# GLA readout moved behind the barrier and onto GpSimd in a one-layer hybrid decoder

## The chip, the cores and the metric

One core of a Trainium2 chip runs the whole step. Its engines are TensorE (PE; PEld is its weight load), VectorE (DVE), ScalarE (ACT), GpSimd (POOL) and SyncE (SP), which issues the DMAs; each works through its own queue in order, and they wait for each other by semaphores. The time is the device time of one execution in microseconds.

## The reference

The prompt has 2048 tokens of width 1024, and there are 8 sample sequences of 8 tokens each. One layer does, cut to what matters here:

```python
z = rmsnorm(x) @ w_in                  # q, k, v, indexer, and the GLA group
score = sum_h iw * relu(iq . ik)       # indexer scores, then top 256 keys per query
a_o = softmax attention over the picked keys
g_o, S = gla_chunked(gq, gk, gv, log_a, s0)
# gla_readout, the part that the change moves:
y = o * lax.rsqrt(jnp.mean(o * o, axis=-1, keepdims=True) + RMS_EPS) * g
g_o = y * jax.nn.silu(r)
x = x + concat(a_o, g_o) @ w_out
x = x + swiglu(rmsnorm(x))
```

## The kernel before

The prompt is worked in 8 blocks of 256 tokens (block 0 also carries the 64 sample tokens through the projections, block 1 does their attention). A list of steps, `PLAN`, is written out by `plan()`, and every engine walks the same list and does its own part of each step, so the list sets the order on all queues. In block b the steps are:

- `PR` and `P`: norm and input projections, with the GLA group's steps among them (`E1` to `E5`, `GA`, `GC`). `w.oT` (four heads by 256 tokens, 128x1024 in f32) holds the GLA output, `w.gr` its gate.
- `O`: output projection of block b-1, which reads `mixA` and `mixG` (the attention's and the GLA's share, as two f16 halves).
- `GD1`: ACT squares `oT` into `o2`; PE sums it over the head with a product of ones (L1059); ACT scales, then takes Ln and Exp(-0.5 x) for the root `oroot` and raises `g_root`.
- `U`, the first four (`HEAD_USES`): gate and up products of block b-1. ACT evacuates them (L1403, L1404, L1406), POOL makes silu times up and its f16 halves (L2089 to L2098), every second step.
- `GD2`: ACT takes the tanh of `gr` and scales it (`g_tanh`); DVE does a Newton step on the root (four passes), multiplies `oT` by it, makes `gr` the silu, multiplies, casts to the high half in `mixG` and subtracts for the low half: nine passes of 128x1024.
- `BAR`: a barrier of PE, ACT, DVE and POOL. It is there because the scores overwrite what the projections left in the tile `T`.
- The attention of block b, with the remaining `U` and most `D` products (down projection) of block b-1 dealt in between by weights (`interleaved`). First the scores, `I` (b, chunk of 512 keys, head), two query tiles each: PE's product into one of four banks, ACT's relu (L1432), DVE's sum over heads into the score row (L1892, L1896). PE runs at most four tiles ahead of ACT and ACT four ahead of DVE. Then `DIAG` (POOL masks the diagonal), `K` (32 rounds of a binary search for the 256th score, DVE counting one tile and ACT the other), `KE` (the picking), and 16 attention units `A`.

In block 0 there is nothing to score; it goes from its barrier straight to the units. The functions that the diff touches:

Of the kernel before, what the change touches and what calls it, by code (L numbers as in the profile page):

```python
# [11 lines left out]
ALU = mybir.AluOpType  # L12
# [132 lines left out]
def p_cols(b):  # L145
    return WIDE if b == 0 else TOK
# [10 lines left out]
def o_uses(b):  # L157
    return [[t] for t in range(KT)] if b == 1 else [[t, t + 1] for t in range(0, KT, 2)]
# [17 lines left out]
HEAD_USES = 4  # L176
# [7 lines left out]
def attention_steps(b, dense):  # L184

    out = []
    if b == 1:
        out += [(("LD", b, n), 5.0) for n in range(DB + 3)]
        out.append((("IS0", b), 5.0))
        out += [(("IS", b, s), 1.5) for s in range(DB)]  # L190
        out.append((("IS9", b), 1.0))
        out += [(("KS", b, r), 1.3) for r in range(ROUNDS_S)]
        out.append((("AS0", b), 4.0))
        out += [(("AS", b, s), 5.0) for s in range(DB)]
        out.append((("AS9", b), 1.0))
        out.append((("BAR", b), 0.5))
    i0, i1 = tiles_of(b)
    keys = 128 * (i1 + 1)
    if b:
        for c, (k0, kn) in enumerate(score_chunks(i1)):  # L200
            for h in range(HEADS):
                out.append((("I", b, c, h), 0.5 * kn / 512))
    out.append((("DIAG", b), 0.5))
    if b:
        out += [(("K", b, r), keys / 960.0 + 1.2) for r in range(ROUNDS)]
        out += [(("KE", b, i0, part), 1.7 * keys / 960.0) for part in range(KEEP_PARTS)]
    out.append((("A0", b), 1.0))
    left = max(0.0, sum(w for _, w in dense) - sum(w for _, w in out))
    for n in range(UNITS):
        parts = groups(tiles_of(b)[n // HEADS])  # L210
        for g in range(parts):
            out.append((("A", b, n, g), left / UNITS / parts))
        if b and n < KEEP_PARTS:
            out.append((("KE", b, i1, n), 0.0))
        if n == 9 and b + 1 < NBLK:
            out.append((("XP", b + 1), 0.0))
        if n == 12 and b + 1 < NBLK:
            out.append((("PQ", b + 1), 0.0))
    out.append((("AE", b), 1.0))
    return out  # L220
# [24 lines left out]
def plan():  # L245
    steps = [("START", 0), ("PQ", 0)]
    for b in range(NBLK):
        if b >= 2:
            steps += [("D", b - 2, dt) for dt in range(KT - D_TAIL, KT)]
        if b:  # L250
            steps.append(("BAR", b))
        steps.append(("PR", b))
        if b:
            uses = [("O", b - 1, k) for k in range(len(o_uses(b - 1)))]
            half = len(uses) // 2
            if b >= 2:
                steps += [("YS", b - 2)] + uses[:half] + [("YR", b - 2)] + uses[half:]
            else:
                steps += uses
            steps.append(("XF", b - 1))  # L260
        after = E_NARROW if b else E_WIDE
        for k in range(len(p_uses(b))):
            steps.append(("P", b, k))
            if b == 0 and k < 4:
                steps += [("B", 0, 2 * k), ("B", 0, 2 * k + 1)]
            for what in after.get(k, []):
                if what[0] == "F":
                    if b:
                        steps.append((what, b - 1))
                elif what in ("GC0", "GC1"):  # L270
                    steps.append(("GC", b, int(what[2])))
                elif what[:3] == "GSN":
                    steps.append(("GSN", b, int(what[3])))
                else:
                    steps.append((what, b))
        dense = []
        if b:
            u, d = dense_steps(b - 1)
            head = [s for s, _ in u[:HEAD_USES]]
            steps += [("GD1", b)] + head[:2] + [("GD2", b)] + head[2:]  # L280
            dense = u[HEAD_USES:] + d[:KT - D_TAIL]
        steps.append(("BAR", b))
        steps += interleaved(attention_steps(b, dense), dense)
    b = NBLK - 1
    steps += [("D", b - 1, dt) for dt in range(KT - D_TAIL, KT)] + [("XF", b), ("BAR", b)]
    for k in range(len(o_uses(b))):
        steps += [("O", b, k)] + ([("OS", b, k - 1)] if k else [])
    steps += [("OS", b, len(o_uses(b)) - 1), ("FR", b)]
    u, d = ([s for s, _ in part] for part in dense_steps(b))
    steps += u[:4] + [("YS", b - 1)] + u[4:6] + [("YR", b - 1)] + u[6:]  # L290
    for dt in range(KT):
        steps += [d[dt]] + ([("DS", b, dt - 1)] if dt else [])
    return steps + [("DS", b, KT - 1), ("YR", b)]
# [58 lines left out]
def last_product(kind, b, k):  # L352
    at = AT[kind, b, k]
    return tiles_in(at)[-1] + 1
# [40 lines left out]
def layer(nc, a):  # L395
    with ExitStack() as ctx:
# [119 lines left out]
        def views(b):  # L516
            return narrow if b else wide
# [62 lines left out]
        def S(name):  # L580
            if name not in sems:
                sems[name] = ctx.enter_context(nc.semaphore(name))
            return sems[name]
# [899 lines left out]
        def _(dve):  # L1483
            v = nc.vector

            def newton(ms, r, tmp, out, up=1.0):
                v.tensor_tensor(tmp, r, r, ALU.mult)
                dve.drain()
                v.tensor_tensor(tmp, tmp, ms, ALU.mult)
                dve.drain()  # L1490
                v.tensor_scalar(tmp, tmp, -0.5 * up, 1.5 * up, ALU.mult, ALU.add)
                dve.drain()
                v.tensor_tensor(out, tmp, r, ALU.mult)
                dve.drain()
# [146 lines left out]
            for at, step in enumerate(PLAN):  # L1641
# [222 lines left out]
                    last.then_inc(S("gs_new"), 1)  # L1864
                if kind == "GD2":
                    w = views(b)
                    NT = p_cols(b)
                    high, low = (mixG[:, half, :, 0:NT] for half in range(2))
                    dve.wait_ge(S("g_root"), b + 1)

                    newton(w.o2, w.oroot, w.tmp, w.oroot, 0.5 * M_UP)
                    v.tensor_tensor(w.oT, w.oT, w.oroot, ALU.mult)
                    dve.wait_ge(S("g_tanh"), b + 1)
                    v.scalar_tensor_tensor(w.gr, w.tg, 1.0, w.gr, ALU.add, ALU.mult)
                    if b:
                        dve.wait_ge(S("products"), last_product("O", b - 1, len(o_uses(b - 1)) - 1))
                    dve.drain()
                    v.tensor_tensor(w.oT, w.oT, w.gr, ALU.mult)
                    dve.drain()
                    v.tensor_copy(high, w.oT)  # L1880
                    dve.drain()
                    v.tensor_tensor(low, w.oT, high, ALU.subtract)
                if kind == "I":
                    c, h = step[2:4]
                    for i in tiles_of(b):
# [12 lines left out]
                if kind == "K":  # L1898
                    r = step[2]
                    m = ROUNDS * (b - 1) + r  # L1900
                    if r == 0:
                        dve.wait_ge(S("i_diag"), 2 * b)
                        v.memset(tries[:, 0:2], 0).then_inc(S("k_tried"), 1)
                        dve.drain()
                    count(row_of(2 * b), tries[:, 0:1].bitcast(F32), ALU.is_ge, -float(TOPK), reach[:, 0:1])
                    dve.wait_ge(S("k_signs"), m + 1)
                    last = turn_back(r)
                    if r + 1 < ROUNDS:
                        last.then_inc(S("k_tried"), 1)
                    dve.drain()  # L1910
# [80 lines left out]
        def _(pool):  # L1991
            g = nc.gpsimd

            def folded(t, NT):

                for rows in (4, 2, 1):
                    last = g.tensor_tensor(t[:, 0:rows * NT], t[:, 0:rows * NT], t[:, rows * NT:2 * rows * NT], ALU.add)
                    if rows > 1:
                        pool.drain()
                return last  # L2000
# [9 lines left out]
            for at, step in enumerate(PLAN):  # L2010
# [58 lines left out]
                if kind == "GSN":  # L2069
                    s = step[2]  # L2070
                    if s >= 2:
                        pool.wait_ge(S("gs_u"), s - 1)
                    if s == 0:
                        for k, ts in enumerate(p_uses(0)):
                            if any(TILES[u][0] == "gv" for u in ts):
                                wait_evacuated(pool, "P", 0, k)
                    g.tensor_scalar(gvz[0:NS, s % 2, :], wide.gv[0:NS, 2, :], cst[0:NS, C_ROW + s:C_ROW + s + 1],
                                    None, ALU.mult).then_inc(S("gs_gvz"), 1)
                if kind == "U" and step[2] % 2 == 1:
                    NT = f_cols(b)  # L2080
                    half, fs = u_uses(b)[step[2]]
# [145 lines left out]
```

## Time and profile before

| | us |
|---|---|
| median of 3 executions | 3894.35 |
| lowest, highest | 3879.74, 3899.37 |
| the profiled execution | 3899.37 |
| its span, first to last instruction | 3897.5 |

The profiled execution is the slowest of the three, 0.13% above the median; 1.9 us of it lie outside the span. Its mean granted TensorE clock is 0.907. The page shows, in 40 equal slices of the span (97.4 us each), how full each engine is in tenths and what clock TensorE was granted:

```profile
PE   5948777548878888878897888967889788996798
DVE  3645536555574355742577355864478734787400
ACT  2343432433363324522274324733256433664321
POOL 0111331012244212412232112411133111330051
PEclk9869888759989999889998999999999899998999
```

PE is high but not full, and DVE's tenths rise and fall with the stages of a block. POOL is the emptiest engine. A line of the timeline reads: start, duration, engine, line of the kernel, operation, what is written and read, shape, and in brackets how long the engine stood idle and what released it. "DVEq" or "POOLq" as the releaser is an engine's queue, at a barrier its arrival there.

### The profile page before, as it was taken

Reading aid. Unit: us, or ns where it says so; the run is one execution under the profiler, and the core shown is the slowest. Engines: PE = TensorE matmul, PEld = TensorE weight load, DVE = VectorE, ACT = ScalarE, POOL = GpSimd, SP = SyncE. Lnnn points to the kernel's source line nnn. Section 1 sums busy time; section 2 is a strip of 40 time slices with the busy share of each in tenths; the row PEclk is TensorE's granted clock in tenths of the full one; section 3 lists DMA queues with packets and bytes.
Section 4 is the critical chain, followed back from the end, with each engine's and each line's share of the span. In section 5 each row is a group of like instructions: output and inputs, shape, how many; then the busy total and the mean of one; then the engine's idle time right before and its main releaser. Section 6 shows DMA issues by size and latency. Waiting matters only on the chain.

```text
span 3897.5 us, 70741 instructions
## 1 busy us (share of the span) xinstructions
PE 3132.6 (80%) x27830; PEld 2485.9 (64%) x27830; DVE 2123.6 (54%) x4380; ACT 1572.7 (40%) x2666; POOL 923.0 (24%) x881
## 2 busy tenths in 40 slices
PE   5948777548878888878897888967889788996798
PEld 3737655337556676667776676856767567684687
DVE  3645536555574355742577355864478734787400
ACT  2343432433363324522274324733256433664321
POOL 0111331012244212412232112411133111330051
PEclk9869888759989999889998999999999899998999
DMA  4417565105355443424443253512435034360254
GB/s 131 153 59 247 167 198 180 51 25 197 118 163 187 153 165 123 138 86 153 142 139 99 94 173 103 188 57 95 162 113 178 27 118 152 114 195 1 87 196 151
DMA packets 200605, 514.40 MB, mean 132 GB/s; under 512 B 20258, under 2 KB 79474, under 8 KB 200146
## 3 DMA queue, kind: packets, MB, share of 16 engines
q1 hardware_dynamic: 200274, 509.88, 40.0%
q8 instruction: 220, 3.60, 0.4%
q14 instruction: 111, 0.91, 0.1%
HBM read 443.67 MB, written 66.15 MB: 131 GB/s over the span
## 4 chain that ended last, share of the span: by engine, by line
PE 25%; issue 23%; DVE 10%; POOLq 8%; ACT 7%; POOL 3%; DVEq 2%; DMA 1%; ACTq 1%; SPq 0%
PE bank L800 7%; PE bank L801 6%; PE bank L802 6%; PE bank L840 2%; ACT T L1463 2%; DVE T L1606 2%; POOLq L2092 2%; POOLq L2095 2%; POOLq L2090 2%; POOL FR L2098 1%; DMA FR<-in_xT 1%; ACT T L1213 1%; DVE T L1594 1%; POOLq L2097 1%; ACT T L1204 1%
## 5 line engine op out<-in xcount | busy, mean ns | idle before, releaser
L800 PE MATMUL bank<-FR,ring 128*128 128x256 f16 (+1 forms) x3872 | 1091.7, 282 | 58.8 <-ACT ev L1406 18.9
L801 PE MATMUL bank<-FR,ring 128*128 128x256 f16 (+1 forms) x3872 | 1090.7, 282 | 0.0
L802 PE MATMUL bank<-FR,ring 128*128 128x256 f16 (+1 forms) x3872 | 1089.5, 281 | 0.0
L800 PE MATMUL bank<-T,ring 128*128 128x256 f16 (+3 forms) x1632 | 468.3, 287 | 120.7 <-DVE kT L1745 54.7
L800 PEld LDWEIGHTS bank<-FR,ring 128*128 128x128 f16 x3872 | 386.6, 100 | 137.2 <-ACT ev L1406 23.4
L801 PE MATMUL bank<-T,ring 128*128 128x256 f16 (+3 forms) x1632 | 467.7, 287 | 0.0
L802 PE MATMUL bank<-T,ring 128*128 128x256 f16 (+3 forms) x1632 | 466.8, 286 | 0.0
L801 PEld LDWEIGHTS bank<-FR,ring 128*128 128x128 f16 x3872 | 386.4, 100 | 66.6
L802 PEld LDWEIGHTS bank<-FR,ring 128*128 128x128 f16 x3872 | 386.4, 100 | 66.0
L1463 ACT ACTIVATE T<-T,tries 128x512 f16<-128x512 f32 (+6 forms) x224 | 305.0, 1361 | 144.5 <-DVE tries L1532 127.1
L1538 DVE TENSOR_SCALAR_CACHE_REDUCE T<-T,tries 128x384 f16<-128x384 f32 (+10 forms) x245 | 347.8, 1419 | 24.6
L1606 DVE SCALAR_TENSOR_TENSOR T<-bank,T 128x512 f16<-128x512 f32 (+3 forms) x320 | 191.7, 608 | 239.5 <-ACT T L1213 237.4
L2089 POOL TENSOR_TENSOR ev<-ev 128x512 f32<-128x512 f32 (+1 forms) x99 | 124.0, 1252 | 711.8 <-ACT ev L1404 711.4
L827 PE MATMUL bank<-kT,q 128*128 128x256 f16 (+3 forms) x384 | 137.1, 358 | 187.2 <-DVE mx L1594 166.7
L840 PE MATMUL bank<-cst,T 128*128 128x128 f32 x1088 | 208.2, 314 | 88.5 <-ACT T L1204 87.7
L800 PEld LDWEIGHTS bank<-T,ring 128*128 128x128 f16 (+1 forms) x1632 | 165.7, 102 | 166.0 <-DVE kT L1745 57.1
L1213 ACT ACTIVATE T<-bank 128x512 f16<-128x512 f32 (+3 forms) x320 | 169.2, 533 | 250.2 <-PE bank L840 249.1
L1594 DVE CUSTOM_DVE_ANT_0 T<-bank,T 128x256 f32<-128x256 f32 (+3 forms) x384 | 196.3, 531 | 130.8 <-PE bank L829 74.9
L840 PEld LDWEIGHTS bank<-cst,T 128*128 128x128 f32 x1088 | 143.8, 160 | 143.7 <-ACT T L1204 133.5
L800 PE MATMUL bank<-vtok,T 128*128 128x64 f16 x1088 | 147.7, 206 | 96.1 <-DVE T L1606 94.9
L2103 POOL TENSOR_TENSOR FR<-FR,ev 128x256 f32<-128x256 f32 (+1 forms) x56 | 44.5, 794 | 711.3 <-ACT ev L1415 711.3
L1204 ACT ACTIVATE T<-T,nmax 128x128 f32<-128x128 f32 (+15 forms) x128 | 153.6, 1200 | 140.5 <-DVE nmax L1599 140.2
(317 smaller groups left out, 6426.3 us busy)
## 6 DMA issues: line engine op xcount, KB each, us to landing
ring<-halves_kept SPq DMA_DIRECT2D x605, 512.0 KB, 3.5
halves_kept<-ring SPq DMA_DIRECT2D x93, 512.0 KB, 5.3
ring<-halves_kept SPq DMA_DIRECT2D x52, 384.0 KB, 3.5
kT<-in_w_gu SPq DMA_DIRECT2D x33, 512.0 KB, 6.4
kT<-in_w_in SPq DMA_DIRECT2D x18, 512.0 KB, 6.2
ikT<-in_w_gu SPq DMA_DIRECT2D x17, 512.0 KB, 6.4
T<-in_xT SPq DMA_DIRECT2D x8, 1024.0 KB, 7.2
FR<-in_xT SPq DMA_DIRECT2D x8, 1024.0 KB, 10.1
```

The costliest lines, as they stand in the source:

```text
L800: mm(o, lhs[0], rhs[0], start=first, stop=False)
L801: mm(o, lhs[0], rhs[1], start=False, stop=False)
L802: return mm(o, lhs[1], rhs[0], start=False, stop=last)
L827: mm(bank[2 + n % 2][:, 0:kn], q[:, h, cq:cq + 128], kT[:, h // 4, 0, k0:k0 + kn], start=True, stop=False)
L840: last = nc.tensor.transpose(bank[4 + n % 2][:, 128 * (t % 4):128 * (t % 4) + 128], lg[:, u % 2, 128 * t:128 * t + 128], ident)
L1204: A(lg[:, u % 2, 0:128 * (i + 1)], lg[:, u % 2, 0:128 * (i + 1)], ACT.Exp, bias=nmax[:, u % 2:u % 2 + 1], accum_out=den[:, u % 4:u % 4 + 1 ...
L1213: A(pT[:, m % 3, 0, 0:w, :], bank[4 + n % 2][:, 0:128 * w].rearrange("p (t n) -> p t n", n=128), ACT.Copy, scale=P_UP).then_inc(S("a_pTh"), 1)
L1463: A(signs[:, 0:keys], row_of(i), ACT.Sign, scale=-1.0, bias=tries[:, 1:2].bitcast(F32), accum_out=reach[:, 2:3])
L1538: v.tensor_scalar(marks[:, 0:keys], view, cand, start, over, ALU.add, accum_out=into)
L1594: v.tensor_tensor_reduce(lg[:, u % 2, k0:k0 + kn], bank[2 + n % 2][:, 0:kn], m, 1.0 / Q_SCALE, OUTSIDE, ALU.add, ALU.max, mx[:, u % 2, c:c ...
L1606: v.scalar_tensor_tensor(pT[:, m % 3, 1, 0:w, :], bank[4 + n % 2][:, 0:128 * w].rearrange("p (t n) -> p t n", n=128), P_UP, pT[:, m % 3, 0 ...
L2089: g.tensor_tensor(x, x, y, ALU.mult)
```

## The change

Three things. In `attention_steps` of blocks 2 to 7, `GD1` is put behind the second score step and `GD2` behind the fifth, with weight 0 (so that the dealing of U and D products stays as it was); blocks 0 and 1 keep both ahead of their barrier, block 1 behind its four U steps. Of DVE's nine passes of GD2, eight go to POOL, which gets a `newton` of its own; DVE keeps the pass that makes the silu and raises `g_silu`, for which POOL waits. And DVE's first search round waits for POOL's last pass (`g_read`), since the search's `marks` overlay `oT`.

```diff
@@ attention_steps
+    n = 0
     if b:
         for c, (k0, kn) in enumerate(score_chunks(i1)):
             for h in range(HEADS):
+                if b > 1 and n in (2, 5):
+                    out.append((("GD1" if n == 2 else "GD2", b), 0.0))
                 out.append((("I", b, c, h), 0.5 * kn / 512))
+                n += 1
@@ plan
-            head = [s for s, _ in u[:HEAD_USES]]
-            steps += [("GD1", b)] + head[:2] + [("GD2", b)] + head[2:]
+            steps += [s for s, _ in u[:HEAD_USES]]
             dense = u[HEAD_USES:] + d[:KT - D_TAIL]
+        if b == 1:
+            steps += [("GD1", b), ("GD2", b)]
         steps.append(("BAR", b))
@@ vector
                 if kind == "GD2":
                     w = views(b)
-                    NT = p_cols(b)
-                    high, low = (mixG[:, half, :, 0:NT] for half in range(2))
-                    dve.wait_ge(S("g_root"), b + 1)
-
-                    newton(w.o2, w.oroot, w.tmp, w.oroot, 0.5 * M_UP)
-                    v.tensor_tensor(w.oT, w.oT, w.oroot, ALU.mult)
                     dve.wait_ge(S("g_tanh"), b + 1)
-                    v.scalar_tensor_tensor(w.gr, w.tg, 1.0, w.gr, ALU.add, ALU.mult)
-                    if b:
-                        dve.wait_ge(S("products"), last_product("O", b - 1, len(o_uses(b - 1)) - 1))
-                    dve.drain()
-                    v.tensor_tensor(w.oT, w.oT, w.gr, ALU.mult)
-                    dve.drain()
-                    v.tensor_copy(high, w.oT)
-                    dve.drain()
-                    v.tensor_tensor(low, w.oT, high, ALU.subtract)
+                    v.scalar_tensor_tensor(w.gr, w.tg, 1.0, w.gr, ALU.add, ALU.mult).then_inc(S("g_silu"), 1)
@@ vector, K, first round
+                        dve.wait_ge(S("g_read"), b + 1)
@@ gpsimd
+            def newton(ms, r, tmp, out, up=1.0):
+                g.tensor_tensor(tmp, r, r, ALU.mult)
+                pool.drain()
+                g.tensor_tensor(tmp, tmp, ms, ALU.mult)
+                pool.drain()
+                g.tensor_scalar(tmp, tmp, -0.5 * up, 1.5 * up, ALU.mult, ALU.add)
+                pool.drain()
+                g.tensor_tensor(out, tmp, r, ALU.mult)
+                pool.drain()
...
+                if kind == "GD2":
+                    w = views(b)
+                    NT = p_cols(b)
+                    pool.wait_ge(S("g_root"), b + 1)
+                    high, low = (mixG[:, half, :, 0:NT] for half in range(2))
+
+                    newton(w.o2, w.oroot, w.tmp, w.oroot, 0.5 * M_UP)
+                    g.tensor_tensor(w.oT, w.oT, w.oroot, ALU.mult)
+                    pool.drain()
+                    pool.wait_ge(S("g_silu"), b + 1)
+                    g.tensor_tensor(w.oT, w.oT, w.gr, ALU.mult)
+                    if b:
+                        pool.wait_ge(S("products"), last_product("O", b - 1, len(o_uses(b - 1)) - 1))
+                    pool.drain()
+                    g.tensor_copy(high, w.oT)
+                    pool.drain()
+                    g.tensor_tensor(low, w.oT, high, ALU.subtract).then_inc(S("g_read"), 1)
```

On ACT in block 3 before, behind the last projection: the square, the scale, Ln and Exp with their table loads, the evacuation of U0 and U1 (L1403 to L1406), then tanh and copy. U2 and U3 and, behind the barrier, twelve relus follow.

```order
L1351 ACTIVATE T<-T 128x1024
L1358 ACTIVATE T<-bank,cst 128x512 x2
L1361 ACT_TABLE_LOAD
L1361 ACTIVATE T<-T 128x1024
L1363 ACT_TABLE_LOAD
L1363 ACTIVATE T<-T 128x1024
L1403 ACTIVATE ev<-bank 128x512
L1404 ACTIVATE ev<-bank 128x512
L1406 ACTIVATE ev<-bank 128x512
L1367 ACTIVATE T<-T 128x1024
L1368 ACTIVATE T<-T,gates 128x1024
```

On ACT in block 3 now, from the evacuation of U3 (L1411) over the barrier; L1437 is the relu of the scores, L1356 the square, L1366 and L1368 the root, L1372 and L1373 tanh and copy.

```order
L1411 ACTIVATE ev<-bank 128x512
L1437 ACTIVATE T<-bank 128x512 x4
L1356 ACTIVATE T<-T 128x1024
L1363 ACTIVATE T<-bank,cst 128x512 x2
L1366 ACT_TABLE_LOAD
L1366 ACTIVATE T<-T 128x1024
L1368 ACT_TABLE_LOAD
L1368 ACTIVATE T<-T 128x1024
L1437 ACTIVATE T<-bank 128x512 x6
L1372 ACTIVATE T<-T 128x1024
L1373 ACTIVATE T<-T,gates 128x1024
L1437 ACTIVATE T<-bank 128x512 x2
```

GD1 has moved from ahead of U0 to between the fourth and fifth relu, GD2's part to between the tenth and eleventh. The count of table loads is the same.

On POOL in block 3 now, behind the last pass for U3 (L2118) and over the barrier; L1988 to L1994 are the Newton step, L2109 and L2111 the first passes for U4. Before, the passes for U4 followed those for U3 directly.

```order
L2118 TENSOR_TENSOR FR<-ev,FR 128x2x256
L1988 TENSOR_TENSOR T<-T 128x1024
L1990 TENSOR_TENSOR T<-T 128x1024
L1992 TENSOR_SCALAR T<-T 128x1024
L1994 TENSOR_TENSOR T<-T 128x1024
L2089 TENSOR_TENSOR T<-T 128x1024
L2092 TENSOR_TENSOR T<-T 128x1024
L2096 CAST mixG<-T 128x4x256
L2098 TENSOR_TENSOR mixG<-T,mixG 128x4x256
L2109 TENSOR_TENSOR ev<-ev 128x512
L2111 TENSOR_TENSOR ev<-ev 128x512
```

Eight passes of 128x1024 have come onto POOL's queue between its work for U3 and for U4, beside DVE's score passes.

## Rows read from the trace of the kernel before

**Rows 1.** The page: busy us (share of the span) and instructions of each engine.
```profile
PE 3132.6 (80%) x27830; PEld 2485.9 (64%) x27830; DVE 2123.6 (54%) x4380; ACT 1572.7 (40%) x2666; POOL 923.0 (24%) x881
```

**Rows 2.** Block 7: us; PE, PEld, DVE, ACT, POOL busy (x); PEclk; DMA; GB/s.
```profile
3298.00:3328.00 30.00, 23.47 (x202) 20.50 (x203) 15.70 (x9) 12.81 (x16) 15.06 (x10) 0.97 0.49 165
3328.00:3384.00 56.00, 52.42 (x300) 26.95 (x299) 43.37 (x64) 37.25 (x69) 5.85 (x5) 0.95 0.17 57
3384.00:3492.00 108.00, 107.58 (x986) 96.16 (x985) 93.88 (x163) 87.75 (x122) 48.20 (x46) 1.00 0.61 198
```

**Rows 3.** Timeline, PE after the search of block 7; [idle before <- releaser].
```profile
3524.41 0.61 PE L827 MATMUL bank<-kT,q 128*128 128x512 f16 x1 [4.94 <-DVE mx L1594]
```

**Rows 4.** Timeline, PE in block 3: sums, first U product, first score.
```profile
1480.49 1.99 PE L1059 MATMUL bank<-T,cst 128*128 128x256 f32 x8 [1.82 <-ACT T L1351]
...
1482.32 0.27 PE L800 MATMUL bank<-FR,ring 128*128 128x256 f16 x1
...
1508.32 0.58 PE L1095 MATMUL bank<-ikT,iq 128*128 128x512 f16 x1 [4.88 <-POOLq L589]
```

**Rows 5.** Timeline, POOL and DVE in block 3, ahead of the barrier.
```profile
1504.15 1.81 POOL L2094 TENSOR_TENSOR ev<-ev 128x512 f32<-128x512 f32 x1 [1.16 <-ACT ev L1406]
1506.10 0.61 POOL L2096 CAST FR<-ev 128x512 f16<-128x512 f32 x1
1506.85 1.15 POOL L2098 TENSOR_TENSOR FR<-ev,FR 128x512 f16<-128x512 f32 x1
...
1488.62 1.23 DVE L1487 TENSOR_TENSOR T<-T 128x1024 f32<-128x1024 f32 x1 [13.93 <-ACT T L1363]
1489.92 2.13 DVE L1489 TENSOR_TENSOR T<-T 128x1024 f32<-128x1024 f32 x1
```

**Rows 6.** Timeline, ACT in block 3: GD1, then the fifth relu of the scores.
```profile
1479.38 1.06 ACT L1351 ACTIVATE T<-T 128x1024 f32<-128x1024 f32 x1
...
1487.53 1.06 ACT L1363 ACTIVATE T<-T 128x1024 f32<-128x1024 f32 x1
...
1512.78 0.60 ACT L1432 ACTIVATE T<-bank 128x512 f32<-128x512 f32 x1 [0.26 <-PE bank L1096]
```

**Rows 7.** Granted TensorE clock (PEclk, before the DMA share) in two stretches.
```profile
1507.00:1512.30 5.30, 3.98 (x10) 1.46 (x11) 1.57 (x3) 2.16 (x4) 1.01 (x1) 0.50 0.01 3
1480.00:1482.50 2.50, 2.01 (x10) 1.70 (x11) 0.00 (x0) 0.43 (x1) 0.00 (x0) 1.00 0.50 192
```

**Rows 8.** POOL's groups by line and shape: busy us, mean ns.
```profile
L1997 POOL TENSOR_TENSOR FR<-FR 128x1024 f32<-128x1024 f32 x11 | 26.1, 2374 | 70.6 <-ACT FR L1423 49.4 <-ACT FR L1418 21.2
L2077 POOL TENSOR_SCALAR FR<-FR,cst 64x512 f32<-64x512 f32 x8 | 13.0, 1632 | 51.0 <-PE bank L1047 50.6 <-issue 0.4
```

**Rows 9.** Timeline, scores: DVE and POOL after U4 in block 3, DVE alone in block 7.
```profile
1523.22 4.46 DVE L1896 SCALAR_TENSOR_TENSOR T<-T,iw 128x512 f32<-128x512 f32 x4 [4.23 <-ACT T L1432]
1522.87 1.27 POOL L2089 TENSOR_TENSOR ev<-ev 128x512 f32<-128x512 f32 x1 [14.86 <-ACT ev L1404]
1524.28 1.53 POOL L2091 TENSOR_TENSOR ev<-ev 128x512 f32<-128x512 f32 x1
...
3347.63 9.35 DVE L1896 SCALAR_TENSOR_TENSOR T<-T,iw 128x512 f32<-128x512 f32 x14
```

**Rows 10.** Timeline: barriers of blocks 2, 1, 0, with what is computed from there.
```profile
1041.07 0.59 PE L1095 MATMUL bank<-ikT,iq 128*128 128x512 f16 x1 [9.99 <-DVEq L589]
1051.76 6.31 DVE L1896 SCALAR_TENSOR_TENSOR T<-T,iw 128x512 f32<-128x512 f32 x8 [2.71 <-ACT T L1432]
1062.93 3.99 DVE L1896 SCALAR_TENSOR_TENSOR T<-T,iw 128x128 f32<-128x128 f32 x8 [2.43 <-ACT T L1432]
...
447.92 0.37 PE L800 MATMUL bank<-FR,ring 128*128 128x256 f16 x1 [13.95 <-DVEq L589]
...
214.68 1.27 ACT L1363 ACTIVATE T<-T 128x1280 f32<-128x1280 f32 x1
230.72 0.27 PE L827 MATMUL bank<-kT,q 128*128 128x128 f16 x1 [18.57 <-DVEq L589]
```
## The prediction

> **What bounds the kernel now.** I read the page's busy shares first, then one late block by stretches, then the four engines' timelines around the fork in the attention of that block. No engine is full over the span: PE 80%, DVE 54%, ACT 40%, POOL 24% [rows 1]. Stretch by stretch in block 7 [rows 2]: up to the barrier PE is busy 23.5 of 30 us; in the index scores (the I steps) PE shows 52.4 of 56 us, but much of it at a low rate, waiting for banks; in the 32 rounds of the search (K) PE is full for 108 us while DVE and ACT are busy 94 and 88. So a block is a row of stages, each behind a barrier or a chain through DVE, and what a stage loses is lost unless the next one has slack. At the end of the search PE waits 4.94 us for DVE [rows 3], so it is the DVE chain that ends last there, and what delays DVE before the search delays the block. Blocks 3 to 7 repeat the same pattern around the change, so I work out block 3 (scores from 1508 us) and count it five times.
>
> **What the change does in blocks 2 to 7.** Three moves: the sum of squares and its roots on ACT and PE (GD1) go from ahead of the barrier to behind the second I step; the readout arithmetic (GD2) goes behind the fifth; and eight of its nine passes go from DVE to POOL, one (with `w.gr`) stays on DVE.
>
> *Gain ahead of the barrier.* PE now stands 1.82 us for ACT's square, then does the ones products, and U0 starts at 1482.32 [rows 4]; without that it starts where the projections end, 1478.67 (1480.49 less 1.82): 3.7 us earlier. The barrier is released by POOL, which ends the last group of U at 1506.85 + 1.15 = 1508.00, and PE starts 0.32 us later after 4.88 us of waiting [rows 4, 5]. The releaser is POOL, not DVE, so DVE's nine passes of GD2 are hidden under U0 to U3 today and removing them as such gives nothing, but for what they do to POOL: its product next to them takes 1.81 us, alone 1.27 [rows 5]. Gain 3.7 + 0.5 = 4.3 us per block (rounded up).
>
> *Hold of ACT by GD1.* From the start of the square to the end of the last root it is 1479.38 to 1487.53 + 1.06 = 9.2 us, all one chain: square, PE's sums, scale, table load, Ln, table load, Exp [rows 6]. The two loads stay two. Before, PE ran U0 beneath it. Now it stands between the relus of the second and third I step; PE can only fill the three score banks that are free and then stands, and DVE gets nothing. The fifth relu starts 0.26 us after the fourth has ended now [rows 6]. The clock adds to it: the granted clock is 0.50 just after the barrier wait and 1.00 where the sums run today [rows 7]. Eight products in 1.99 us at the high level cost up to 1.7 more at the low one; I take half, 0.8. Hold 10.0 us (9.2 to 10.9).
>
> *GD2 on POOL, alone.* Five two-input passes of 128x1024 at 2.37, a subtraction to f16 at twice 1.15 less the fixed part, 2.1, the cast from 0.61 for half the size, 1.05, seven gaps of 0.14 [rows 5, 8]. A one-input TENSOR_SCALAR of this size isn't in the trace: the cast gives 1.1, the row of L2077 (1.63 us for half the size and half the partitions) gives 3.1. I take 1.1, the row with all partitions and no per-partition operand. Sum 17.1 us, up to 19.1. POOL has nothing else to do before U4's group, so by itself this is free except in blocks 0 to 2.
>
> *What it does to DVE.* An I step on DVE reads relu and score row, both in SBUF. Next to POOL's work such passes stretch: the 128x1024 pass takes 1.23 alone and 2.13 beside POOL's; four score passes take 4.46 us beside two POOL passes of 1.27 and 1.53, where fourteen alone take 9.35, 0.67 each [rows 5, 9]. So each POOL pass of 1.27 costs DVE (4.46 - 2.67)/2 = 0.9 us: they take turns, and DVE stands for all of POOL's pass but 0.37 us. For GD2: five times 2.0, the cast and TENSOR_SCALAR 0.7 each, the subtraction 1.7: 13.1 us, less 0.5 for a first pass that finds DVE idle: 12.6 us. POOL waits in turn for a DVE pass (0.6) before each, and for `g_silu`, which DVE gives only after the tenth score pass, so GD2 ends some 23 us after it starts, which the 34 us of scores in block 3 cover.
> The Trainium skill (SBUF — State Buffer, "SBUF: two separate sides") speaks against this change: the port pair that VectorE and GpSimd share is an exclusive lock, held for the whole instruction, and the loser blocks fully, also for a VectorE pass with two SBUF inputs. By that rule DVE would stand for whole passes, 3.0 us more per block (eight times 0.37). The trace agrees with the turns and shows 0.37 us less for each pass.
>
> *The rest.* The pass left on DVE is 1.3 us. ACT's tanh and copy (2.2 us) now stand before the last two relus ahead of U4; PE's U4 (5.4 us) covers them. DVE stands idle for 4.23 us during U4 today [rows 9]; with DVE behind, that idle time vanishes: -4.2.
> Block 3 to 7, each: -4.3 + 10.0 + 12.6 + 1.3 - 4.2 = +15.4; five: +77.
> Block 2: PE waits 9.99 us for DVE at this barrier [rows 10], which ends late because weight halves queue behind GD2. Now U3 ends at 1027.4, POOL 3.0 us after ACT's 0.5, PE starts near 1031 instead of 1041.07: -10. Scores: +10.0 + 12.6 + 1.3, less idle times of 2.71 and 2.43 = +18.8. Net +8.8.
> Block 1: GD1 and GD2 both stand between U3 and the barrier. U3 ends at 447.92 - 13.95 = 433.97 today, 3.7 sooner then, and with its evacuation of 0.6 we are at 431, GD1 9.2, POOL 17.1: PE starts at 457.6 instead of 447.92 [rows 10]: +9.7.
> Block 0: the root ends at 214.68 + 1.27 = 215.95, POOL's passes of 128x1280 cost 17.1 x 1.25 = 21.1, PE starts near 237.0 instead of 230.72 [rows 10]: +6.3.
> Sum: 77 + 8.8 + 9.7 + 6.3 = 101.8 us on the profiled execution's 3899.4 (span 3897.5), 4001.2. That execution lies 0.13% above the median of 3894.35, so the median comes to 3996.
>
> **Rivals.** *No turns.* If the score passes and POOL's don't disturb each other, the 12.6 us fall away: blocks 3 to 7 cost 10.0 + 1.3 - 4.2 - 4.3 = 2.8 each, 14; block 2 is bound by POOL, whose GD2 (to 31.8 us after the barrier) and U group (4.6) keep DIAG, about 11 later than today's 26, less 10: +1; blocks 0 and 1 +16: 31 us, 3925. For it: POOL is idle there today, so only two passes show the effect; against it: both samples of rows 5 and 9 agree.
> *The stretch is hidden, not slower.* One mechanism: the length of a block is set by PE's own work from the scores on (the search has PE full, 107.6 of 108 us [rows 2]), so that PE's U and D products run while DVE is behind, and what it loses is found again in the attention units. It decides where the stretch of the scores that gets through is below 4.3 us per block. At none, blocks 2 to 7 give -31.5 and blocks 0 and 1 +16: 3879. Against it: PE's queue is in order, so it stands in GD1 too, and it waits for DVE at the search's end [rows 3].
> *Longer locks.* DVE stands for whole POOL passes (8 x 0.37 = 3.0 us in six blocks), or the TENSOR_SCALAR takes 3.1 us (2.0 more in eight blocks): 16 to 18 us more, 4012 to 4014.
>
> **How the numbers follow.** Forecast 0.55 (own range 3965 to 4010); no turns, or a part of it, 0.20; hidden 0.08; longer locks 0.17. The predicted time is 3996. The range 3922 to 4022 leaves out the hidden case and the outer ends of the two others. A change under 0.5% (19 us) can't be told from none here. Faster by more than that needs more than the hidden case: 0.04; within 0.5%: that case's rest and the lowest end of no turns, 0.09; slower 0.87.
>
> **What would show it.** PE's wait at the barriers of blocks 3 to 7 stays near 4.5 us, but it comes 4.3 us sooner after the projections; in block 2 the wait falls from 10 to about 4, in block 1 it grows from 14 to 27. The ACT timeline has 9.2 to 10.9 us between fourth and fifth relu. DVE's score passes next to GD2 stretch to 2 to 3 us where they are two-input, some eight of them per block. Barrier to first count in block 3 grows from 35 to about 55 us. The prediction is wrong if the score passes keep 0.67 us beside POOL, or if the search's end comes less than 10 us later after the barrier than before.

## The result, and the profile after

The changed kernel takes 4008.14 us (median of 4 runs, 4001.55 to 4009.93), the kernel before 3891.31 us (4 runs): a ratio of 1.0298, interval 1.0274 to 1.0321, which is 107 to 125 us more. The forecast was 3996, with a range of 3922 to 4022. The profiled execution took 4003.77 us (span 4001.8), 104.4 us more than the one of before; the sum of the prediction had 101.8 for that difference. A part of its terms was too small and a part too large, as the sections below show.

The page after, its shares and one of its groups (line, engine, operation, operands, count | busy us, mean ns | idle us before, with what ended it):

```profile
PE 3155.1 (79%) x27830; PEld 2490.8 (62%) x27830; DVE 2099.4 (52%) x4316; ACT 1575.6 (39%) x2666; POOL 1039.6 (26%) x945
...
L1887 DVE SCALAR_TENSOR_TENSOR T<-T,iw 128x512 f32<-128x512 f32 (+3 forms) x266 | 257.1, 1033 | 71.8 <-ACT T L1437 71.5
```

Beside [rows 1], POOL has 117 us more, and DVE only 24 us less although 64 of its passes are gone. The reason stands in the second line. The same group of the kernel before:

```profile
L1896 DVE SCALAR_TENSOR_TENSOR T<-T,iw 128x512 f32<-128x512 f32 (+3 forms) x266 | 176.7, 730 | 37.6 <-ACT T L1432 36.4
```

Not one score pass has been added (266 and 266), but they take 80.4 us more, 13.4 in each of the six blocks from 2 to 7, and DVE waits 35 us more for relus ahead of them. That is what happens in blocks 2 to 7 in two numbers: the passes stretch, and the relus come late.

The time by stages is read from the PE timeline at four events of each block: the end of the projections, the first score product behind the barrier, the start of the search on DVE, and its end. The table gives the first two lengths in us (the search itself, and what follows, differ by 0 to 2.4 us in both directions).

| block | before: projections to scores | after | before: scores to search | after |
|---|---|---|---|---|
| 2 | 27.32 | 16.36 | 26.60 | 49.21 |
| 3 | 29.66 | 25.30 | 34.83 | 54.69 |
| 4 | 29.67 | 25.29 | 38.27 | 58.58 |
| 5 | 29.69 | 25.29 | 42.48 | 62.64 |
| 6 | 29.67 | 25.29 | 55.58 | 76.18 |
| 7 | 29.67 | 25.30 | 57.58 | 77.56 |

In blocks 3 to 7 the way to the barrier is 4.4 us shorter and the scores 19.9 to 20.6 us longer: 79 us together. Block 2 gives -11.0 and +22.6. In blocks 1 and 0 GD2 stands ahead of the barrier or of DIAG, and PE's wait there has grown from 13.95 to 23.70 and from 18.57 to 26.00 us:

```profile
463.05 0.37 PE L805 MATMUL bank<-FR,ring 128*128 128x256 f16 x1 [23.70 <-POOLq L594]
...
236.78 0.27 PE L832 MATMUL bank<-kT,q 128*128 128x128 f16 x1 [26.00 <-POOLq L594]
```

So the terms are 79.0 + 11.7 + 9.8 + 7.4 = 107.9 us, against 104.3 between the spans and 116.8 between the medians. The difference of -3.6 to the spans lies in stretches in which both programs do the same: over the ten profiled executions of this study the first attention product of block 0 lies anywhere from 222.3 to 243.3 us, and over the five kernels in which DVE does GD2 still from 222.3 to 234.0. I therefore compare lengths between two events, not positions.

Block 3 after, from the barrier on (timeline: start, us, engine, line, operation, count, [idle before <- releaser]):

```profile
1523.24 0.58 PE L1100 MATMUL bank<-ikT,iq 128*128 128x512 f16 x1 [4.33 <-POOLq L594]
...
1525.99 1.15 ACT L1437 ACTIVATE T<-bank 128x512 f32<-128x512 f32 x2 [0.26 <-PE bank L1101]
1527.22 1.06 ACT L1356 ACTIVATE T<-T 128x1024 f32<-128x1024 f32 x1
1530.36 1.27 ACT L1363 ACTIVATE T<-bank,cst 128x512 f32<-128x512 f32 x2 [2.08 <-PE bank L1064]
1531.68 1.28 ACT L1366 ACT_TABLE_LOAD   x1
1532.98 1.06 ACT L1366 ACTIVATE T<-T 128x1024 f32<-128x1024 f32 x1
...
1536.34 2.04 ACT L1437 ACTIVATE T<-bank 128x512 f32<-128x512 f32 x4
...
1526.62 1.42 DVE L1887 SCALAR_TENSOR_TENSOR T<-T,iw 128x512 f32<-128x512 f32 x2 [0.37 <-ACT T L1437]
1536.95 12.47 DVE L1887 SCALAR_TENSOR_TENSOR T<-T,iw 128x512 f32<-128x512 f32 x6 [8.91 <-ACT T L1437]
1549.35 1.21 DVE L1873 SCALAR_TENSOR_TENSOR T<-T 128x1024 f32<-128x1024 f32 x1
1550.48 10.80 DVE L1887 SCALAR_TENSOR_TENSOR T<-T,iw 128x512 f32<-128x512 f32 x6
...
1538.64 2.61 POOL L1990 TENSOR_TENSOR T<-T 128x1024 f32<-128x1024 f32 x1
1541.41 1.29 POOL L1992 TENSOR_SCALAR T<-T 128x1024 f32<-128x1024 f32 x1 [0.16 <-issue]
...
1555.02 2.38 POOL L2098 TENSOR_TENSOR mixG<-T,mixG 128x1024 f16<-128x1024 f32 x1
```

Two things are to be seen. Between the fourth and the fifth relu ACT works through GD1 for 9.2 us (1527.14 to 1536.34), and DVE stands idle for 8.91 us until a relu comes. Then six score passes take 12.47 us, where [rows 9] had 0.67 us for one: POOL is in GD2 from 1536.60 to 1557.40 all the while.

### The profile page after: what moved, and what is told of

Read it like the earlier page. It is cut to its first block, busy times and chain, and to the rows that moved or that the text cites. A ratio compares the mean times of both kernels' runs of the same rounds, so it can differ in the third digit from the quotient of the medians.

```text
span 4001.8 us, 70748 instructions
## 1 busy us (share of the span) xinstructions
PE 3155.1 (79%) x27830; PEld 2490.8 (62%) x27830; DVE 2099.4 (52%) x4316; ACT 1575.6 (39%) x2666; POOL 1039.6 (26%) x945
## 2 busy tenths in 40 slices
DMA packets 200605, 514.40 MB, mean 129 GB/s; under 512 B 20258, under 2 KB 79474, under 8 KB 200146
## 4 chain that ended last, share of the span: by engine, by line
issue 27%; PE 21%; DVE 9%; POOLq 8%; ACT 8%; POOL 3%; DVEq 2%; DMA 2%; ACTq 1%; SPq 0%
PE bank L805 5%; PE bank L807 5%; PE bank L806 5%; ACT T L1468 2%; PE bank L845 2%; DVE T L1611 2%; POOLq L2110 2%; POOLq L2115 2%; DMA FR<-in_xT 2%; POOLq L2112 2%; POOL FR L2118 1%; ACT T L1218 1%; DVE T L1887 1%; DVE T L1599 1%; ACT T L1209 1%
## 5 line engine op out<-in xcount | busy, mean ns | idle before, releaser
L1887 DVE SCALAR_TENSOR_TENSOR T<-T,iw 128x512 f32<-128x512 f32 (+3 forms) x266 | 257.1, 1033 | 71.8 <-ACT T L1437 71.5
L2109 POOL TENSOR_TENSOR ev<-ev 128x512 f32<-128x512 f32 (+1 forms) x99 | 123.5, 1248 | 593.6 <-ACT ev L1409 593.1
L1100 PE MATMUL bank<-ikT,iq 128*128 128x512 f16 (+3 forms) x304 | 130.9, 434 | 118.6 <-ACT T L1437 89.9
```

The costliest lines, as they stand in the source:

```text
L1100: mm(o, iq[:, h, cq:cq + 128], ikT[:, 0, k0:k0 + kn], start=True, stop=False)
L1887: v.scalar_tensor_tensor(out, relu[:, n % 4, 0:kn], wt, out, ALU.mult, ALU.add).then_inc(S("i_added"), 1)
```

## The experiments

My theory was that two moves, each by itself, cost here: GD1 holds ACT between two relus while PE has only three score banks to fill, and POOL's passes and DVE's score passes take turns. The rivals were that the loss is one of place alone (any work between the scores delays the search), that it is one of engine alone (POOL is slower, wherever the work stands), or that something in common (the clock, DMA) is behind it.

### 1. The places alone

```diff
 GD1 and GD2 stand between the scores, as after
 vector, GD2:
+    newton(w.o2, w.oroot, w.tmp, w.oroot, 0.5 * M_UP)
+    v.tensor_tensor(w.oT, w.oT, w.oroot, ALU.mult)
+    ...
+    v.tensor_tensor(low, w.oT, high, ALU.subtract)
 gpsimd, GD2:
-    (the eight passes)
```

> The order of the change alone: GD1 behind the second and GD2 behind the fifth score step in blocks 2 to 7, all nine passes of GD2 still on DVE. My theory has the cost of the change in two parts, the hold of ACT by GD1 (9.2 us) and the turns between POOL's and DVE's passes (12 to 13 us). Here only the hold stays, and DVE has 10.5 us of passes of its own (seven of 1.23, two of 0.66, gaps): blocks 3 to 7 each -4.4 + 9.2 + 10.5 - 4.2 = +11.1, 56 together; block 2 +7; block 1 0 to +3; block 0 nothing: about +64 us over the kernel before, ratio 1.016 to 1.017. Rival, only the order costs: as much as the whole change, +104 us (1.027 to 1.030). Rival, only the engine costs: near 1.000.

Measured: 3956.66 us, ratio 1.0176 (1.0152 to 1.0199), 65.6 us above the kernel before of the same chip (3891.05), where the stages give 66.1: the way to the barrier is 25.28 us in blocks 3 to 7, as after, and the scores are 14.7 to 16.4 us longer than before; block 2 gives 7.0, and in block 1 PE's wait at the barrier grows from 13.95 to 16.67 us. Its DVE timeline in block 3:

```profile
1514.94 4.07 DVE L1901 SCALAR_TENSOR_TENSOR T<-T,iw 128x512 f32<-128x512 f32 x6 [9.03 <-ACT T L1437]
1518.92 1.22 DVE L1492 TENSOR_TENSOR T<-T 128x1024 f32<-128x1024 f32 x1
...
1529.89 1.23 DVE L1887 TENSOR_TENSOR mixG<-T,mixG 128x1024 f16<-128x1024 f32 x1
1531.04 4.06 DVE L1901 SCALAR_TENSOR_TENSOR T<-T,iw 128x512 f32<-128x512 f32 x6
```

The score passes keep 0.68 us each. What DVE pays here is the wait of 9.03 us and its own nine passes, 12.2 us from 1518.92 to 1531.12, which before lay hidden under U. So the places cost some 66 us with no turns in them, and the engine adds the rest, 41.8 us by the stages: 14.5 in blocks 0 and 1, where POOL is slower and nothing covers it, and 4.5 or 4.6 in each block from 2 to 7. In blocks 3 to 7 the changed kernel's score passes keep DVE busy 15.2 us longer than they do here, and its other passes only 1.2 us instead of 11.5. The two nearly cancel: the readout costs DVE 4.9 us more on the other engine than on its own.

### 2. The engine alone

```diff
 GD1 and GD2 stand ahead of the barrier, as before
 gpsimd, GD2:
+    newton(w.o2, w.oroot, w.tmp, w.oroot, 0.5 * M_UP)
+    ...
+    g.tensor_tensor(low, w.oT, high, ALU.subtract).then_inc(S("g_read"), 1)
```

DVE keeps its one pass. The search's wait for `g_read` is left out, since GD2 ends ahead of the barrier.

> The engine of the change alone: eight of nine passes of GD2 on POOL, all steps where they were, so GD2 stands between the POOL passes for U1 and for U3, ahead of the barrier. POOL's 17.2 us then lie on the way to the barrier: POOL's first U group ends near 1496.5 in block 3's terms, GD2 at 1513.7, the second U group at 1519.4, PE starts at 1519.7 instead of 1508.3, +11.4 in each of blocks 3 to 7; block 2 +10, block 1 +3.6, block 0 +6.3: +77 us, ratio 1.020. Rival, POOL has room and DVE is relieved ahead of the barrier: no change.

Measured: 3986.57 us, ratio 1.0249 (1.0229 to 1.0268), 95.5 us more. That is over what I expected. The barrier of block 3:

```profile
1538.77 0.58 PE L1095 MATMUL bank<-ikT,iq 128*128 128x512 f16 x1 [17.45 <-POOLq L589]
```

PE waits 17.45 us where it waited 4.88 [rows 4], so the way to the barrier grows by 12.56 us in each of blocks 3 to 7 (1.2 more than I had worked out) and by 11.4 in block 2. Blocks 1 and 0 pay 9.1 and 7.4; for block 1 I had expected 3.6, and that is the largest miss in this sum. With the scores 1.3 us shorter over blocks 3 to 7 together and 1.0 longer in block 2, the stages sum to 90 us, and the profiled executions differ by 85.9. Here no score pass is stretched more than before; the same work is simply late. Both moves alone cost, and they don't add: 66 and 96 against 117 together.

So neither rival of one part alone holds. Nor does one of something in common: in the changed kernel the loss lies between the end of the projections and the search (in blocks 0 and 1, at the wait before the barrier), the stages behind differ by 2.4 us at most, and the bytes moved by DMA are the same, 514.40 MB in both pages.

### 3. Six of the eight passes left out in blocks 2 to 7

```diff
-    newton(w.o2, w.oroot, w.tmp, w.oroot, 0.5 * M_UP)
-    g.tensor_tensor(w.oT, w.oT, w.oroot, ALU.mult)
+    if b < 2:
+        newton(w.o2, w.oroot, w.tmp, w.oroot, 0.5 * M_UP)
+        g.tensor_tensor(w.oT, w.oT, w.oroot, ALU.mult)
...
-    g.tensor_tensor(w.oT, w.oT, w.gr, ALU.mult)
+    if b < 2:
+        g.tensor_tensor(w.oT, w.oT, w.gr, ALU.mult)
```

The normalization and the gate of the readout are left out in these blocks; the cast and the subtraction stay.

> The changed kernel, with six of POOL's eight passes of GD2 (the Newton step's four and both products) left out in blocks 2 to 7; waits, order, cast and subtraction stay. If DVE pays for each POOL pass beside its score passes (2.0 us for a two-input pass, 0.7 for the TENSOR_SCALAR, 0.5 less for the first), each of six blocks gets 10.2 us shorter between barrier and search: -61 us, 3943 against 4004 in a profiled execution, and the score passes go back to 0.67 us. Rival, GD2 on POOL costs by its own length through the wait for it: nothing changes as long as it ends before the scores, 4004.

Measured (one execution): 3945.62 us. In blocks 3 to 7 the scores are 9.2 to 12.5 us longer than before, 10.4 in the mean, against 20.2 after: six POOL passes are worth 9.8 us per block, 1.6 each. On DVE they are worth more, 12.4 us of busy time, but 2.6 of them only fill time in which DVE otherwise stands idle. Of the 10.4 us that are left, 8.3 are idle time of DVE, which fits the hold of ACT by GD1.

### 4. GD1 back ahead of U0

```diff
-                if b > 1 and n in (2, 5):
-                    out.append((("GD1" if n == 2 else "GD2", b), 0.0))
+                if b > 1 and n == 5:
+                    out.append((("GD2", b), 0.0))
...
-            steps += [s for s, _ in u[:HEAD_USES]]
+            steps += ([("GD1", b)] if b > 1 else []) + [s for s, _ in u[:HEAD_USES]]
```

> The changed kernel with GD1 back ahead of U0 in blocks 2 to 7; GD2 stays behind the fifth score step, on POOL. If GD1 holds ACT, PE and DVE for its whole 9.2 us among the scores, this takes 9.2 less 0.3 off there and puts 3.7 back ahead of U0: -5.2 in each of six blocks, -31 us against the change, some +73 over the kernel before, ratio 1.019. Rival, the hold is covered by the turns that DVE takes with POOL anyway (both delay the same thing): then putting it back costs 3.7 per block, +22 us, ratio 1.035.

Measured: 3961.11 us, ratio 1.0171 (1.0148 to 1.0194). The way to the barrier is 29.1 us again in blocks 3 to 7, and the scores are 9.3 to 9.8 us longer than before (mean 9.5) instead of 20.2. So GD1 between the relus costs 10.7 us of scores and gives 3.8 us ahead of them: 6.9 lost per block. With 6.1 in block 2 that is 40.6 us by the stages and 47 between the medians, where I had expected 31. Of the 10.7 us, 9.1 are idle time of DVE and 1.6 are score passes that are stretched less here. The rows of block 3 show where those come from:

```profile
1520.62 1.89 POOL L1988 TENSOR_TENSOR T<-T 128x1024 f32<-128x1024 f32 x1 [0.34 <-issue]
...
1522.53 2.98 DVE L1883 TENSOR_SCALAR T<-T,iw 128x512 f32<-128x512 f32 x2 [35.01 <-ACT T L1437]
```

POOL does its first pass of GD2 here before DVE has a relu to work on, so that pass stretches nothing; in the changed kernel the score pass beside it takes 2.09 us instead of 0.67, which is most of the 1.6.

### 5. DVE's work left out, places as before

```diff
 vector, GD2:
+    if b < 2:
         newton(w.o2, w.oroot, w.tmp, w.oroot, 0.5 * M_UP)
         v.tensor_tensor(w.oT, w.oT, w.oroot, ALU.mult)
...
+    if b < 2:
         v.tensor_tensor(w.oT, w.oT, w.gr, ALU.mult)
```

This is the kernel before with six of DVE's passes left out in blocks 2 to 7 (the same part of the computation as in 3). It shows what taking them off DVE could give, at their old place.

> The kernel before, with six of DVE's nine passes of GD2 (Newton step and both products) left out in blocks 2 to 7. If those passes are hidden under U0 to U3 in blocks 3 to 7, as the prediction has it, the time from the last projection to the first score product falls only by what POOL's product regains, 29.7 to 29.1 us; block 2, where the barrier waits for DVE, falls from 27.3 to 17 or 18. Sum about -12 us. Rival, relieving DVE ahead of the barrier is worth its length: 8 us per block, -48.

Measured (one execution): 3882.87 us, 10 us below the kernel before (3892.77), where the stages give 5.5. Blocks 3 to 7 reach the scores in 29.1 us instead of 29.7: the passes were hidden but for what they did to POOL's. Block 2 came down to 23.4 us only, where I had written 17 to 18, and its scores grew from 26.6 to 29.1. What holds it ahead of the barrier:

```profile
1018.09 1.84 POOL L2091 TENSOR_TENSOR ev<-ev 128x320 f32<-128x320 f32 x1
1020.08 1.66 POOL L2093 TENSOR_TENSOR ev<-ev 128x320 f32<-128x320 f32 x1
1021.87 1.66 POOL L2096 TENSOR_TENSOR ev<-ev 128x320 f32<-128x320 f32 x1
...
1024.26 0.79 POOL L2100 TENSOR_TENSOR FR<-ev,FR 128x320 f16<-128x320 f32 x1
...
1025.36 0.58 PE L1095 MATMUL bank<-ikT,iq 128*128 128x512 f16 x1 [6.03 <-POOLq L589]
```

POOL took over from DVE as the last to arrive: three of its passes for the last U group take 1.7 to 1.8 us each beside the weight halves that DVE now combines sooner. I had sized the wait that goes, and not the one behind it.

### 6. The barrier ahead of POOL's last U group

The same waits name POOL as the last at the barrier of blocks 3 to 7 [rows 4, 5], with a group of U whose result is read only much later. So on POOL alone that group and the barrier change places, with everything else as before:

```diff
+POOL_ORDER = list(enumerate(PLAN))
+for _at in range(1, len(PLAN)):
+    if PLAN[_at][0] == "BAR" and PLAN[_at - 1][0] == "U" and PLAN[_at - 1][2] == HEAD_USES - 1 and PLAN[_at][1] >= 2:
+        POOL_ORDER[_at - 1], POOL_ORDER[_at] = POOL_ORDER[_at], POOL_ORDER[_at - 1]
...
-            for at, step in enumerate(PLAN):
+            for at, step in POOL_ORDER:
```

> The kernel before, with one thing moved: in blocks 2 to 7 POOL gives its arrival at the barrier ahead of its passes for the last group of U (U2, U3) instead of behind them; it touches nothing there that the barrier guards. In blocks 3 to 7 the barrier is then released by ACT or DVE near 1504.2 instead of POOL at 1508.0: -3.9 us each. POOL's five passes come to stand beside the first score passes; at 0.9 us for each turn DVE loses up to 4 us, which its idle 4.2 us during U4 covers. Block 2 waits for DVE there: nothing. Sum about -15 us, ratio 0.996. Rival, the turns get through: -4.3 + 4 = 0, ratio 1.000.

Measured: 3869.56 us, ratio 0.9938 (0.9922 to 0.9954): 18 to 30 us less than the kernel before. Block 3:

```profile
1484.43 0.60 ACT L1410 ACTIVATE ev<-bank 128x512 f32<-128x512 f32 x1 [4.15 <-PE bank L806]
...
1485.12 0.39 PE L1099 MATMUL bank<-ikT,iq 128*128 128x512 f16 x1 [0.72 <-ACTq L593]
...
1485.20 1.26 POOL L2093 TENSOR_TENSOR ev<-ev 128x512 f32<-128x512 f32 x1 [5.65 <-ACTq L593]
```

PE's wait at the barrier falls from 4.88 to 0.72 us, and ACT's evacuation is now the last. The scores take 0.2 to 1.7 us longer, since the group of U, 6.4 us of POOL, has moved beside them; 3.3 us per block stay. With 1.8 in block 2 the stages give 18.5 us, and the medians 23. The exchange brings the 4.2 us that the change sought ahead of the barrier and moves none of GD1 or GD2.

### 7. Six U products ahead of the barrier in blocks 1 and 2

```diff
+HEAD = {1: 6, 2: 6}
...
-            head = [s for s, _ in u[:HEAD_USES]]
+            head = [s for s, _ in u[:HEAD.get(b, HEAD_USES)]]
```

On top of 6, to fill the waits of 10 and 14 us [rows 10] with PE's own work.

> The kernel of e5_pool_early, and six instead of four U steps ahead of the barrier in blocks 1 and 2, where PE waits 13.95 and 9.99 us for DVE. Two more U steps are 10.6 us of PE work in block 1 and 6.8 in block 2, done while PE stands today, if their weights are there. Theory: what is done ahead is missing behind, in stages that hold PE's queue up: -8 and -5 us on top of e5, ratio 0.992 to 0.994. Rival: block 1's U steps wait for their raw weights by DMA anyway and block 2's later stages end with DVE: no change against e5.

Measured: 3872.51 us, ratio 0.9944 (0.9926 to 0.9962): no gain over 6 that could be measured. PE's wait at the barrier of block 1 fell from 13.95 to 10.54 us. By the trace block 2 as a whole is 9 us shorter (its way to the scores grew from 24.98 to 27.33, and what follows the search fell from 321.12 to 310.64), and block 1 is 4.7 us longer. The medians of 6 runs each, 3869.56 and 3872.51, show nothing of that.

### 8. Writes in the place of the six passes

```diff
 experiment 3, gpsimd, blocks 2 to 7:
+    else:
+        for _ in range(10):
+            g.memset(w.tmp, 0.0)
+            pool.drain()
...
+    else:
+        for _ in range(2):
+            g.memset(w.tmp, 0.0)
+            pool.drain()
```

The six passes of experiment 3 stay left out, and 12.6 us of writes stand in their place, which read no operand.

> The changed kernel, with six of POOL's eight passes of GD2 in blocks 2 to 7 replaced by twelve memsets of 128x1024 (0.95 us each), so that POOL is as long at work beside the score passes but reads nothing; its output is another. If DVE loses to any POOL pass, the stretch from the barrier's release to the search stays as in the changed kernel, 54.7 us in block 3. If only POOL passes that read SBUF and DVE's second input take turns, it falls to that of e3_six_out, 44.1 us, or a little more by POOL's own length.

Measured (one execution): 3948.91 us, against 3945.62 without them. POOL and DVE in block 3:

```profile
1521.02 10.56 POOL L2093 MEMSET T<- 128x1024 f32 x10 [13.67 <-ACT T L1368]
1531.76 2.02 POOL L2101 MEMSET T<- 128x1024 f32 x2 [0.18 <-issue]
1534.00 1.18 POOL L2106 CAST mixG<-T 128x1024 f16<-128x1024 f32 x1 [0.22 <-issue]
1535.33 2.12 POOL L2108 TENSOR_TENSOR mixG<-T,mixG 128x1024 f16<-128x1024 f32 x1
...
1521.39 4.07 DVE L1887 SCALAR_TENSOR_TENSOR T<-T,iw 128x512 f32<-128x512 f32 x6 [8.93 <-ACT T L1437]
...
1534.20 3.53 DVE L1883 TENSOR_SCALAR T<-T,iw 128x384 f32<-128x384 f32 x2
```

Six score passes beside ten writes take 4.07 us, 0.68 each, as if POOL stood still; in the changed kernel six of them beside reading passes take 12.47. The group of score passes has 179.5 us in all here, 184.3 in experiment 3, 257.1 after. In blocks 3 to 7 this kernel still loses 3.4 us each against experiment 3. Of these, 2.1 are busy time of DVE: the writes push cast and subtraction back, onto passes of DVE that wait in turn for those two. Two TENSOR_SCALAR of DVE take 3.53 us beside them, in block 5 3.52 where experiment 3 has 0.87. The other 1.3 are idle time of DVE, and their cause is open. So what POOL reads is what holds DVE, and a pass of DVE with one tensor to read in SBUF is held by it too.

The Trainium skill says of the pair of ports that both engines use (SBUF — State Buffer, "SBUF: two separate sides"): a VectorE pass with two SBUF inputs is held only by a GpSimd operation that reads SBUF. The runs agree, with 0.68 us beside writes and 2.1 beside reads.

## Why the prediction came out as it did

*What bounds the kernel* held: a block is a row of stages, and what the scores lose is not found again in the search or behind it. The rival of the hidden stretch falls: search and attention units moved by 2.4 us at most, with both signs.

*The gain ahead of the barrier* was 4.3 per block (its two terms, 3.7 and 0.5, make 4.2) and is 4.4; PE's wait there stays (4.33).

*The hold of ACT* was 10.0 (9.2 to 10.9). ACT's own stretch is 9.2 us, and by experiment 4 it leaves DVE idle 9.1 us longer. The surcharge of 0.8 in that term was wrong: the ones products took 1.99 us for eight, as before, with a granted clock of 1.00.

```profile
1528.30:1532.00 3.70, 3.67 (x16) 2.22 (x16) 0.00 (x0) 1.58 (x3) 0.00 (x0) 1.00 0.02 4
```

(A stretch of the changed kernel: PE, PEld, DVE, ACT, POOL busy, then PEclk.)

*GD2 alone on POOL* was 17.1, up to 19.1; in block 1, where nothing stands beside it, it takes 17.25 us:

```profile
445.53 1.89 POOL L1988 TENSOR_TENSOR T<-T 128x1024 f32<-128x1024 f32 x1 [5.98 <-ACT T L1368]
447.57 2.34 POOL L1990 TENSOR_TENSOR T<-T 128x1024 f32<-128x1024 f32 x1
450.07 1.82 POOL L1992 TENSOR_SCALAR T<-T 128x1024 f32<-128x1024 f32 x1 [0.16 <-issue]
...
459.47 1.04 POOL L2096 CAST mixG<-T 128x1024 f16<-128x1024 f32 x1
460.66 2.12 POOL L2098 TENSOR_TENSOR mixG<-T,mixG 128x1024 f16<-128x1024 f32 x1
```

The sum is right through two errors: TENSOR_SCALAR takes 1.82 there, not 1.1, and the square, whose two inputs are one tensor, 1.89 instead of 2.37. Beside DVE GD2 lasts 20.8 us, not 23.

*The turns* were 12.6 us per block, and the score passes stretched by 13.4 (80.4 over six blocks), the U passes on POOL that now meet them included. One pass of each in block 3:

```profile
1550.64 2.79 POOL L2092 TENSOR_TENSOR T<-T 128x1024 f32<-128x1024 f32 x1 [2.42 <-DVE T L1873]
...
1551.15 2.83 DVE L1887 SCALAR_TENSOR_TENSOR T<-T,iw 128x512 f32<-128x512 f32 x1
```

The score pass loses 2.16 us of its 2.83, and the price was 2.0. "No turns" falls. "Longer locks" had 3.0 us more per block, 15.6; the 13.4 measured lie between 12.6 and 15.6 and nearer to the forecast.

Put together for blocks 3 to 7, in busy and idle time of DVE between the barrier and the search: stretch 13.3 (forecast 12.6), the pass for `w.gr` 1.2 (1.3), hold 9.1 (10.0), and idle time that vanishes -3.4 (-4.2). The sum is 20.2, and the forecast had 19.7. The errors of the terms, +0.7, -0.1, -0.9 and +0.8, cancel in part, and that the sum is so close is luck to that extent.

*Block 2* is the step that failed: +8.8, measured +11.7. The gain ahead of the barrier came (11.0), but the scores cost 22.6 instead of 18.8. I had subtracted an idle time of DVE of 2.43 us at the second U product as one that vanishes when DVE is behind. It grew to 5.01:

```profile
1083.94 3.99 DVE L1887 SCALAR_TENSOR_TENSOR T<-T,iw 128x128 f32<-128x128 f32 x8 [5.01 <-ACT T L1437]
```

There the 24 products of U run from 1077.43 to 1083.27, 5.84 us, with a granted clock of 0.58; before, the same products took 3.42 us (1058.83 to 1062.25) at 1.00. So an idle time of 2.43 us that I took away is there, and 2.6 longer: 5.0 us more than forecast, of which the other terms of block 2 give 1.2 back. The other one, 2.71 us at the first U product, did vanish.

It is tempting to say that the late DVE did it: ahead of these products PE stood 1 to 2.4 us before each pair of score products, because DVE was slow to free the banks, at a granted clock of 0.50. The other runs don't bear that out. In experiment 2 nothing is late behind the barrier, PE's idle time ahead of these products is that of the kernel before (2.6 us in 12), and yet:

```profile
1070.43:1075.53 5.10, 5.10 (x29) 3.19 (x27) 1.67 (x5) 0.73 (x3) 0.00 (x0) 0.67 0.00 0
...
1076.20 2.13 DVE L1882 SCALAR_TENSOR_TENSOR T<-T,iw 128x128 f32<-128x128 f32 x4 [4.10 <-ACT T L1432]
```

The first row is the stretch of the 24 products, columns as above, and the second is DVE's wait behind them. Experiments 5 and 6 have 5.6 and 5.1 us there too. Only the kernel before and experiment 8 have 3.42. The low clock at this place is shown, and so is the wait that comes with it; what sets the clock there is open.

*Block 1* was +9.7 and PE's wait has grown by 9.75. The wait of 27 us that I had named as a sign is 23.70, because the ones products now stand between U3 and it; from the end of U3 to the barrier it is 27.5 us. In block 2 the wait is 3.32. *Block 0* was +6.3, and the wait there has grown by 7.4: eight passes and their gaps of 128x1280 take 21.8 us (214.66 to 236.46) where I had 21.1, and the end of the chain on DVE that they replace I had only read as a position, which moves from one execution to the next.

*The median.* The sum gave 4001.2 for a profiled execution that then took 4003.8, but I took 0.13% off for the median, as the profiled execution of before lay above its own. The one of after lies 0.11% below its median. These two make 9.5 of the 12 us by which 3996 is short: a single profiled execution does not tell on which side of its median the next one will lie.

Left open: the granted clock at block 2's second U product, and why the steps behind the search take up to 2.4 us more in blocks 4 and 5 and up to 1.8 us less in blocks 1 and 2. Kernels that do the same there differ by as much.

## What to carry over

Before work is moved to an engine that is idle, look at what the neighbour of that engine does in the same stretch: POOL had 76% of the span free, and each of its reading passes beside two-input passes of DVE made the scores 1.6 us longer. Work that lies under a long stage of another engine cost next to nothing here; between two short steps of a chain (relu, score, bank free) 9 us on a third engine were paid in full. And when a wait at a barrier is to go, read who comes last and whether its last piece of work is needed behind the barrier: two entries of one queue exchanged brought 23 us, where the change as a whole lost 117.

## What the runs showed of the hardware

- POOL's writes without an input don't hold DVE's two-input passes (0.68 us each beside ten MEMSET of 128x1024), its reading passes do (2.1 each), and DVE's one-input TENSOR_SCALAR waits for those too (3.53 us for two instead of 0.87).
- On POOL a product whose two inputs are the same tensor takes 1.89 us at 128x1024, with two tensors 2.34; TENSOR_SCALAR takes 1.82 alone, and 1.29 and 1.05 beside DVE's score passes (changed kernel and experiment 4, block 3). I did not expect these to be shorter and have no cause for it.
- The start-up until block 0's first attention product differs by up to 12 us between executions of programs that are the same until there.
